# Fused two-block transformer, one core: where the hybrid attention's helper work runs

**Profile.** How to read it: one execution, slowest core, us unless ns; L and a number is a source line. 1 busy time by engine, 2 the same in 40 slices (tenths; PEclk the granted TensorE clock), 3 DMA queues, 4 the chain that set the end, 5 groups by cost and what they waited for, 6 DMA issues and landing times.

```text
span 1748.4 us, 20780 instructions
## 1 busy us (share of the span) xinstructions
PE 1679.3 (96%) x8496; PEld 1204.8 (69%) x8496; DVE 934.4 (53%) x1317; ACT 636.3 (36%) x826; POOL 117.5 (7%) x91
## 2 busy tenths in 40 slices
PE   8999999999999999999999999999997999999996
PEld 7888877878878888868887787643433777644332
DVE  4754757675465546686686587611114667511114
ACT  4544444354434433443554464211112354211110
POOL 1000060000000000422000000100000000100000
PEclk9999999999999999999999999999999999999998
DMA  7555550655555555515555454799999544799995
GB/s 303 191 189 179 206 172 1 227 182 192 182 191 195 180 190 186 198 49 190 190 191 169 153 216 153 285 429 428 427 427 404 202 145 169 261 426 429 427 427 243
DMA packets 47365, 419.72 MB, mean 240 GB/s; under 512 B 5344, under 2 KB 5344, under 8 KB 9136
## 3 DMA queue, kind: packets, MB, share of 16 engines
q1 hardware_dynamic: 43776, 405.82, 61.0%
q0 software_dynamic: 3504, 12.68, 2.0%
HBM read 417.43 MB, written 1.05 MB: 239 GB/s over the span
## 4 chain that ended last, share of the span: by engine, by line
PE 81%; DVE 9%; DMA 5%; ACT 3%; POOL 1%; issue 1%; DVEq 0%; SPq 0%; POOLq 0%; ACTq 0%
PE hh L1312 11%; PE y L678 10%; PE y L679 10%; PE y L680 10%; PE hh L678 8%; PE hh L680 8%; PE hh L679 8%; DMA wide<-pairs 4%; PE hh L1344 3%; PE turn L1344 3%; DVE w_lo L1940 2%; PE turn L1216 2%; PE y L1355 1%; ACT w_hi L1491 1%; DMA raw<-units 1%; PE turn L798 1%
## 5 line engine op out<-in xcount | busy, mean ns | idle before, releaser
L1940 DVE TENSOR_TENSOR w_lo<-raw,w_hi 128x2048 fp32r<-128x2048 f32 x181 | 411.3, 2290 | 144.2 <-ACT w_hi L1491 143.4
L1491 ACT ACTIVATE w_hi<-raw 128x2048 fp32r<-128x2048 f32 x193 | 365.1, 1912 | 69.9 <-DMA raw<-units 69.7
L678 PE MATMUL hh<-w_hi,xt_hi 128*128 128x512 f32 x704 | 279.0, 396 | 2.0 <-DVE xt_lo L2047 1.1
L680 PE MATMUL hh<-w_hi,xt_lo 128*128 128x512 f32 x704 | 274.6, 390 | 0.0
L679 PE MATMUL hh<-w_lo,xt_hi 128*128 128x512 f32 x704 | 274.2, 389 | 0.0
L678 PE MATMUL y<-w_hi,xt_hi 128*128 128x512 f32 (+1 forms) x464 | 184.1, 397 | 3.4 <-DVE xt_lo L2047 3.1
L680 PE MATMUL y<-w_hi,xt_lo 128*128 128x512 f32 (+1 forms) x464 | 180.0, 388 | 0.0
L679 PE MATMUL y<-w_lo,xt_hi 128*128 128x512 f32 (+1 forms) x464 | 179.9, 388 | 0.0
L1312 PE MATMUL hh<-wide,work 128*64 128x512 f32 x688 | 154.0, 595 | 12.0 <-DMA wide<-pairs 12.0
L678 PEld LDWEIGHTS hh<-w_hi,xt_hi 128*128 128x128 f32 x704 | 132.2, 188 | 30.4 <-DVE xt_lo L2047 2.9
L680 PEld LDWEIGHTS hh<-w_hi,xt_lo 128*128 128x128 f32 x704 | 132.1, 188 | 28.2
(11 more groups left out here) (383 smaller groups left out, 1976.2 us busy)
## 6 DMA issues: line engine op xcount, KB each, us to landing
raw<-units SPq DMA_DIRECT2D x193, 1024.0 KB
wide<-pairs SPq DMA_DIRECT2D x61, 2048.0 KB
extra<-pairs SPq DMA_DIRECT2D x12, 2048.0 KB
xt_wide<-pairs SPq DMA_DIRECT2D x12, 2048.0 KB
wide<-pairs SPq DMA_DIRECT2D x8, 1024.0 KB
late<-pairs SPq DMA_DIRECT2D x5, 1024.0 KB
raw<-pairs SPq DMA_DIRECT2D x5, 1024.0 KB
spare<-pairs SPq DMA_DIRECT2D x2, 2048.0 KB
```

The costliest lines, as they stand in the source:

```text
L678: pe.matmul(dst, left[0], right[0], start=start, stop=False)
L680: return pe.matmul(dst, left[1], right[0], start=False, stop=stop)
L1491: act.activation(hi[r][:, :], raw[r][:, :], ACT.Copy).then_inc(hi_ready, 1)
L1940: dve.tensor_tensor(lo[r][:, :], raw[r][:, :], hi[r][:, :].bitcast(F32), ALU.subtract)\
```

**Old kernel.**

| what | value |
|---|---|
| median of 3 runs | 1750.47 us (1750.35 to 1753.06) |
| the profiled execution's own time | 1750.1 us |
| its span | 1748.4 us |
| mean granted TensorE clock | 0.991 |
| TensorE busy | 1679.3 us (96%) |
| VectorE busy | 934.4 us (53%) |
| ScalarE busy | 636.3 us (36%) |
| GpSimd busy | 117.5 us (7%) |
| mean DMA rate | 240 GB/s |

**Reference program.**

```python
def hybrid_mixer(x, cos, sin, mask, w_in, w_out, lam_vec, subln_g, sink, lambda_init):
    h = x @ w_in                      # 1024 x 2304: dq, dk, dv, sq, sk, sv
    ...
    y_diff = diff_attention(dq, dk, dv, lam, subln_g, lambda_init)
    y_swa = swa_sink_attention(sq, sk, sv, sink, mask)
    return jnp.concatenate([y_diff, y_swa], axis=-1) @ w_out

def diff_attention(...):              # 4 heads, two softmaxes each
        s = jnp.einsum('bqhcd,bkhcd->bhcqk', q_blk, k).astype(jnp.float32) * scale
        p = jax.nn.softmax(s, axis=-1)
        a = p[:, :, 0] - lam * p[:, :, 1]
        return jnp.einsum('bhqk,bkhe->bqhe', a.astype(v.dtype), v)
    ...
    of = of * lax.rsqrt(jnp.mean(jnp.square(of), axis=-1, keepdims=True) + RMS_EPS)

def swa_sink_attention(...):          # 8 query heads in a window of 128, with a sink logit
    m = jnp.maximum(jnp.max(s, axis=-1, keepdims=True), sk)
    e = jnp.exp(s - m)
    p = e / (jnp.sum(e, axis=-1, keepdims=True) + jnp.exp(sk - m))
    o = jnp.einsum('bnhgqk,bnkhd->bnqhgd', p.astype(v.dtype), vb)
```

**Modification.**

- In the hybrid stage VectorE makes all low halves: those of units 7 to 11 during the input projection, that of unit 12 in the middle of the splitting of the attention's output. GpSimd makes none.
- The scores of steps 2 and 3 are made inside the last tile of the input projection; the copy of the values for the first 128 tokens starts when that half of the tile is done. The first two combinations on VectorE come ahead of maxima 2 and 3.
- Of the window steps' copies, ScalarE takes the even ones and VectorE keeps the odd ones. The squares of the differential output go from VectorE to GpSimd.
- In each layer norm GpSimd makes one spare power on a constant, before the moments are there. The spare power waits for the first half of the output to be done.
- Before the experts, the low half of x (128 x 2048) goes from GpSimd to VectorE, between the picking of the slots and the weighing.
- The transfer of the second expert buffer (2 MB) is issued five rounds of the ring before the end of the looped loads, and the loop takes what was unrolled.

```diff
@@ -248,6 +248,8 @@
...
         swa_out = sem("swa_out")
+        values_half = sem("values_half")
+        mix_squared = sem("mix_squared")
         squares = sem("squares")
@@ -365,11 +367,6 @@
...
                 load_split(q, q)
-            rounds = BEFORE_MOE[0] // RAW - 2
-            with sp.Fori(0, rounds) as i:
-                for s in range(RAW):
-                    sp.wait_ge(unit_used, i * RAW + s + 1)
-                    sp.dma_start(raw[s][:, :], units(i * RAW + RAW + s)).then_inc(unit_loaded[s], 32)
@@ -394,8 +391,18 @@
...
+            def load_rounds(first, last):
+                with sp.Fori(0, last - first) as i:
+                    for s in range(RAW):
+                        sp.wait_ge(unit_used, (i + first - 1) * RAW + s + 1)
+                        sp.dma_start(raw[s][:, :], units((i + first) * RAW + s)).then_inc(unit_loaded[s], 32)
+            rounds = BEFORE_MOE[0] // RAW
+            load_rounds(1, rounds - 5)
             load_wide(0, 1)
-            for q in range((rounds + 1) * RAW, BEFORE_MOE[0]):
+            load_rounds(rounds - 5, rounds)
+            for q in range(rounds * RAW, BEFORE_MOE[0]):
                 if q == BEFORE_MOE[0] - 4:
@@ -591,16 +598,11 @@
...
-            def split_low(first, last):
-                for n in range(first, last):
-                    pool.wait_ge(hi_ready, n + 1)
-                    pool.wait_ge(lo_ready, n)
-                    pool.tensor_tensor(lo[n % RAW][:, :], raw[n % RAW][:, :], hi[n % RAW][:, :].bitcast(F32), ALU.subtract)\
-                        .then_inc(lo_ready, 1)
-            def ln_rstd():
+            def ln_rstd(begun, first):
                 pool.wait_ge(const_made, 6)
+                pool.wait_ge(begun, first)
+                pool.tensor_tensor(minus_half[:, 2:3], half_pi[:, 0:1], minus_half[:, 0:1], ALU.pow)
                 for t in range(TT):
@@ -609,16 +611,23 @@
...
+            def first_y(halves):
+                first = seen.ahead(y_half, 1)
+                seen(y_half, halves)
+                return y_half, first
             for l in range(DEPTH):
-                ln_rstd()
+                ln_rstd(*first_y(3))
                 next_ln(a["ln_g"][l, 1], a["ln_b"][l, 1])
-                start = (l * 2 + 1) * FF_UNITS + l * HYBRID_UNITS
-                split_low(start + 7, start + HYBRID_UNITS)
+                for t in range(TT):
+                    pool.wait_ge(diff_read, TT * l + t + 1)
+                    pool.tensor_tensor(rot[:, t], mix[:, t, 0:512], mix[:, t, 0:512], ALU.mult).then_inc(mix_squared, 1)
                 pool.wait_ge(squares, seen(squares, TT))
...
                     .then_inc(sub_rstd, 1)
-                ln_rstd()
+                ln_rstd(*first_y(2))
                 next_ln(a["ln_g"][l, 2], a["ln_b"][l, 2])
@@ -629,16 +638,11 @@
...
                     load(pool_mat, a["window_matrices"], pool_loaded)
-                ln_rstd()
+                ln_rstd(*first_y(3))
                 if l < DEPTH - 1:
...
                     next_ln(a["ln_mix_g_2"][0], a["ln_mix_b_2"][0])
-            def low_x(l):
-                pool.wait_ge(x_high_ready, l + 1)
-                pool.tensor_tensor(x_low[:, :, :], x[:, :, :], x_high.bitcast(F32), ALU.subtract).then_inc(x_low_ready, 1)
@@ -653,19 +657,18 @@
...
-            ln_rstd()
+            ln_rstd(*first_y(2))
             next_ln(a["ln_ffn_g_2"][0], a["ln_ffn_b_2"][0])
-            low_x(0)
-            ln_rstd()
+            first_y(2)
+            ln_rstd(moe_part[0], 1)
             next_ln(a["ln_mix_g_2"][1], a["ln_mix_b_2"][1])
...
                 pool.memset(fresh[:, :, at:at + 1], 1.0).then_inc(fresh_ready, 1)
-            ln_rstd()
+            ln_rstd(*first_y(2))
             next_ln(a["ln_ffn_g_2"][1], a["ln_ffn_b_2"][1])
-            low_x(1)
-            ln_rstd()
+            ln_rstd(moe_part[1], 1)
             pool.wait_ge(gb_loaded, 2 * 16 * 10)
@@ -743,7 +746,7 @@
...
-            def tile(banks, half=None, middle=None, between=None):
+            def tile(banks, half=None, middle=None, between=None, late=None):
@@ -752,6 +755,8 @@
...
                             between()
+                        if u == 1 and t == 1 and late is not None:
+                            late()
                         mm = four(banks[t][:, :], w, u, t)
@@ -943,10 +948,10 @@
...
                         pe.wait_ge(tile_taken, seen(tile_taken, TT))
-                    if i < 8:
+                    if i < 8 or t == 0:
                         pe.wait_ge(pt_ready, seen(pt_ready))
                     else:
-                        pe.wait_ge(swa_pt, 8 * l + i - 7)
+                        pe.wait_ge(swa_pt, 4 * l + (i - 7) // 2)
                     if i in (8, 9):
@@ -973,6 +978,10 @@
...
+                def second_scores():
+                    scores(2)
+                    scores(3)
                 for j in range(5):
@@ -982,16 +991,19 @@
...
                     else:
-                        tile(banks, middle=last_rows if j == 4 else None)
+                        tile(banks, values_half if j == 4 else None, last_rows if j == 4 else None,
+                             late=second_scores if j == 4 else None)
                     if 1 <= j <= 3:
...
-                for i in range(2, 18):
+                turn(0)
+                turn(1)
+                pv(0)
+                for i in range(4, 18):
                     if i < 16:
...
                     turn(i - 2)
-                    if i >= 3:
-                        pv(i - 3)
+                    pv(i - 3)
@@ -1632,15 +1644,19 @@
...
                     act.wait_ge(prob_turned, 16 * l + i + 1)
-                    act.activation(pt1[:, i % 2, 0:T], turn_bank[i % 2][:, 0:T], ACT.Copy).then_inc(pt_ready, 1)
+                    n_ = T if i < 8 else 2 * T
+                    act.activation(pt1[:, i % 2, 0:n_], turn_bank[i % 2][:, 0:n_], ACT.Copy).then_inc(pt_ready, 1)
...
                     exps(i)
-                    if i == 15:
-                        act.wait_ge(sink_ready, l + 1)
-                        act.activation(sink_e, sink_e, ACT.Exp).then_inc(sink_exp, 1)
-                    if 2 <= i < 10:
+                    if i == 3:
+                        copies(0)
+                        copies(1)
+                    elif 4 <= i < 10 or (i >= 10 and i % 2 == 0):
                         copies(i - 2)
+                act.wait_ge(sink_ready, l + 1)
+                act.activation(sink_e, sink_e, ACT.Exp).then_inc(sink_exp, 1)
+                copies(14)
                 for b in range(2):
@@ -1945,12 +1961,6 @@
...
-            def leave_split(times):
-                seen(hi_ready, times)
-                n[0] += times
-                dve.wait_ge(lo_ready, n[0])
             def wait_units(k):
@@ -2117,7 +2127,7 @@
...
                 for j in range(4):
-                    split_to((4, 6, 7, 7)[j])
+                    split_to((4, 6, 9, 10)[j])
                     wait_units((2, 4, 6, 7)[j])
@@ -2129,10 +2139,14 @@
...
                 seen(row_ready, 4 * TT)
+                split_to(HYBRID_UNITS - 1)
                 def values():
-                    wait_units(9)
                     for t in range(TT):
+                        if t == 0:
+                            dve.wait_ge(values_half, l + 1)
+                        else:
+                            wait_units(9)
                         dve.tensor_copy(v1[:, t, 0:512], y_bank[t][0][:, :]).then_inc(tile_taken, 1)
@@ -2172,10 +2186,9 @@
...
-                def square(t):
-                    dve.wait_ge(diff_read, TT * l + t + 1)
-                    link(dve.tensor_tensor(rot[:, t], mix[:, t, 0:512], mix[:, t, 0:512], ALU.mult))
+                def sum_squares(t):
+                    dve.wait_ge(mix_squared, TT * l + t + 1)
                     dve.tensor_reduce(ssq[:, t], heads(rot[:, t]), AX_X, ALU.add).then_inc(squares, 1)
@@ -2191,24 +2204,29 @@
...
-                for i in range(16):
-                    if i == 2:
-                        values()
+                maxima(0)
+                maxima(1)
+                combine(0)
+                combine(1)
+                maxima(2)
+                maxima(3)
+                values()
+                combine(2)
+                for i in range(4, 16):
                     maxima(i)
-                    if i >= 10:
+                    if i >= 11 and i % 2 == 1:
                         copies(i - 2)
-                    if 1 <= i < 9:
+                    if i < 9:
                         combine(i - 1)
...
                     if i in (11, 12):
-                        square(i - 11)
-                    if i in (13, 14):
-                        sub_norm(i - 13)
+                        sum_squares(i - 11)
+                    if i in (14, 15):
+                        sub_norm(i - 14)
                 dve.wait_ge(neg_ready, seen(neg_ready, 16))
...
                 dve.tensor_tensor(sink_e, neg_swa, rows, ALU.add).then_inc(sink_ready, 1)
```

(5 more changed lines are left out.)

**Outcome.** The edit saved 1.2% of the run time.

| | before | after |
|---|---|---|
| median | 1751.76 us (4 runs, 1750.35 to 1755.36) | 1729.64 us (4 runs, 1729.06 to 1729.81) |
| span of the profiled execution | 1748.4 us | 1727.7 us |
| mean granted TensorE clock | 0.991 | 0.995 |
| GpSimd busy | 117.5 us | 63.4 us |

The ratio of after to before is 0.9875, with a 95% interval of 0.9859 to 0.9891: 22.1 us faster by the medians. The prediction was 1739 us, with 1732 to 1746 us as its range; 1729.64 us lies 2.4 us under it. The direction was right, and the gain came out at nearly twice the forecast.

The account below looks back on a forecast made before the run. TensorE was taken to bound the whole kernel, VectorE the hybrid attention. A gain of 5 us a layer, 10 us for both, plus 2 us from spare powers made 12 us: 1739 us, range 1732 to 1746 us.

Parts of the forecast that it names:

- the low half of x on VectorE and the earlier expert transfer I take as neutral: Before the experts and in the transfer order: moving the subtraction to VectorE and issuing the transfer earlier, both counted as neutral.
- The hybrid stages: Attention between the hybrid's projections, 36.4 us and occurring twice: 6.0 us gained less the low halves' cost, 5 us a layer.
- the wait at the head of the attention: After the last projection matmul, TensorE waits 3.3 us for values, maxima and the first combination; this was expected to go.
- the clock, counted at 1.2 us in both layers: Behind the wait at the attention's head: granted clock 0.66 for 5 us, costing at most 1.7 us; 1.2 us counted as returned.
- Low halves on VectorE in the hybrid: Six low halves of 2.29 us each enter VectorE in each hybrid layer; together they may show by 1 us.
- the greatest risk: Five low halves (11.5 us a layer) delay rotations or first maxima, late one shows: 7 us lost against 6, about 1752 us.
- the five early low halves: In the hybrid's input projection: five of VectorE's six low halves, 2.29 us each, were expected to lie in its pauses.
- the sixth: The last low half on VectorE, ahead of the splitting of the last two blocks; it may show by 1 us.
- The spare powers: In the layer norms: a GpSimd power of 1.022 us mean should be shorter when warmed by a spare; 2 us in all.

**Why the gain was forecast at half its size.**

The main cause of the measured 22.1 us is that GpSimd's long subtractions stopped holding up VectorE, on which TensorE waits. The two largest parts rest on it: the 7.2 us before the experts directly, and the 7.9 us in the hybrid stages as the condition for making scores and combinations earlier. With the one subtraction before the experts put back on GpSimd alone the kernel took 1736.8 us instead of 1729.64; a VectorE instruction over 32 columns then lasted 4.49 us instead of 0.19 and ended with GpSimd's instruction. With the low halves of six weight units in each hybrid stage put back alone the kernel took 1741.12 us. These 11.5 us are no share of the 22.1 us, since they hold for the new order of scores and combinations only; with the order, the copies and the squares put back as well it took 1737.49 us. The rest is the earlier transfer, 3.5 us, and the spare powers, 2.9 us.

Point by point:

- **The step that failed: "the low half of x on VectorE and the earlier expert transfer I take as neutral."** The first was worth 7.2 us and the second 3.5 us, by putting each back alone. Together that is 10.7 of the 22.1 us. The prediction gave no reason for the zero. No wait for GpSimd stands among TensorE's waits, and the price of the 4.6 us subtraction stood in the busy time of VectorE. A listing by line hid it in one mean, 2592 ns for a 128x32 and a 128x512 instruction of the same line. TensorE's wait for the chosen slots (4.1 us in two places) was the visible trace of it, and the prediction passed over it.
- **The transfer.** The 2 MB transfer of the second expert buffer had been issued at the start of the state space stage, among the weight units that this stage needs. With the old order of the transfers put back ScalarE waited 3.23 us for a unit, against 1.26 us. In the profiled execution, 2.3 us slower than the median, that stage took 84.96 us instead of 79.77, with TensorE at 1.2 GHz (granted 0.50) in a window behind the wait.
- **The hybrid stages: forecast 10 us, measured 7.9 us by putting all of it back.** Two terms of the sum were mis-sized. One is the wait at the head of the attention: the prediction took the whole 3.3 us from the last projection product to the first transposition after a combination as a wait that would go. In the kernel before TensorE made the scores of two steps and the transposition of one in it, and its idle time was 1.66 us. The stretch from the end of the projection to the output projection shortened from 36.4 to 31.5 us, but scores of 1.1 us had moved ahead of it. The other is the clock, counted at 1.2 us in both layers. In the profiled execution of the kernel before it fell in the first hybrid stage alone, which took 116.42 us, against 115.40 us for the second; in the kernel with the hybrid part put back it fell in both (granted 0.66 and 0.74).
- **Low halves on VectorE in the hybrid** were put down as a cost of up to 1 us a layer and as the greatest risk. They were the condition of the gain from the new order: with GpSimd making them and all else changed, a combination of two softmaxes lasted 4.28 us in place of 0.48, and the kernel was slower than with the old hybrid stage (1741.12 against 1737.49 us). In the old order a combination was held up too (2.31 us), but VectorE then still waited 1.48 us for TensorE, so it cost little; the new order had no such pause. VectorE's pauses held the five early low halves, and TensorE's waits do not show the sixth.
- **The Trainium skill**, "SBUF — State Buffer", section "Who interferes with whom", gives the rule by which this could have been foreseen: two VectorE inputs in SBUF against a GpSimd instruction that reads SBUF. In the trace of the kernel before VectorE's rotations and maxima, which read TensorE's banks, kept their usual lengths while GpSimd worked (0.69 us for a sum and for a maximum over 512 columns). The combination (2.31 us long in place of 0.48) and the routing instruction (4.49 us in place of 0.19), whose inputs are in SBUF, did not; the trace agrees.
- **The spare powers**, one on a constant ahead of each norm's own, were sized at 2 us and gave 2.9 us: without them the kernel took 1732.57 us.
- **The clock** was counted in the hybrid stages only. It fell in five places before the last norm in the kernel before and in two after; the windows below full clock sum to 12.0 us against 3.4 us of missing full-speed time. Part of the gains above came back this way; how much of each is not told apart.

Put back one at a time, the four parts cost 7.2, 7.9, 3.5 and 2.9 us, 21.5 us in sum, against 22.1 us measured, so by the medians little is left to a common effect. By the ratios to the kernel before, each uncertain by about 3 us, they cost 6.0, 5.8, 1.9 and 1.9 us, 15.6 us in sum, so a common effect of some us is not excluded. Which wait of TensorE is followed by a fall of the clock is not settled. With the subtraction on GpSimd TensorE waited about 2 us in both routings, in the kernel before and in the one with the subtraction put back. In the first the clock fell behind the second routing alone, in the other behind the first alone.

**What to carry to other kernels.**

When a tiny VectorE instruction with two operands in SBUF has a mean length far above its size, look for a GpSimd instruction that ends at the same moment: the time is booked as busy, and the waits show only what TensorE loses behind it. Before work goes from VectorE to GpSimd, look at what VectorE does meanwhile. Here instructions that read PSUM kept their lengths beside GpSimd, and those with two inputs in SBUF did not. Cutting GpSimd's work into eight pieces spread the delay of VectorE and removed less than a fifth of it (4.3 to 3.5 us). When several parts are changed, put each back alone and compare stage by stage; undone together, they hide that one is the condition of another.

**What was not expected of the hardware.**

- GpSimd's power over 128x1 takes 1.59 or 1.60 us the first time in a norm (nine of ten norms of the kernel before) and 0.55 us the second. A spare one on a constant, issued 4.5 to 7.2 us ahead, takes the long time itself in most norms (1.54 to 2.27 us, and 0.56 us in three of ten). What makes the first one long stays open; behind the spare power it takes 0.55 us in all ten norms.
- The delay seems to go both ways: eight subtractions of 128x256 on GpSimd took 6.97 us beside VectorE's routing, and the same data in one instruction 4.61 us. An instruction of VectorE with a single operand, 128x8, took 0.42 us beside the pieces in place of 0.17; why stays open.
